# Three low halves of the key and value weights formed by GpSimd

### What does this kernel compute?

```python
def reference(x, ...):
    h = rms_norm(x, attn_norm[l])
    proj = h @ w_in[l]                     # 2048 columns of x into u, q, keys, values, gates
    u, q, kc, vc, ks_, vs_, kw, vw, gates = jnp.split(proj, IN_SPLITS, axis=-1)
    y_ssm = s5_glu(u, ...)                 # diagonal complex scan over 256 tokens, then a gated unit
    y_nsa = nsa_mixer(q, kc, vc, ks_, vs_, kw, vw, gates, ...)
    x = x + jnp.concatenate([y_ssm, y_nsa], axis=-1) @ w_out[l]
    h = rms_norm(x, ffn_norm[l])
    x = x + swiglu(h, w_ffn_gate[l], w_ffn_up[l], w_ffn_down[l])
    return rms_norm(x, final_norm)
```

### What was edited?

Halves 29, 31 and 33 join the list of halves whose low part GpSimd forms; GpSimd does so behind its decay table, in that order. VectorE's calls for these halves stay in the program text, where `lo` returns at once for halves that are GpSimd's. TensorE waits for them on GpSimd's semaphore.

```diff
 EARLY_LOWS = ()
 POOL_LOWS = (27,)
-LO_ON_POOL = EARLY_LOWS + POOL_LOWS
+LATE_LOWS = (29, 31, 33)
+LO_ON_POOL = EARLY_LOWS + POOL_LOWS + LATE_LOWS
...
             pool.wait_ge(c_done, 1)
             step.then(nc.gpsimd.tensor_copy(decay[:], cols[:, 2, :].unsqueeze(2).broadcast_to([P, PAIRS, OWN])))
             nc.gpsimd.memset(decay[:, :, 0:1], 0.0).then_inc(decay_done, 1)
+            for n in LATE_LOWS:
+                lo(n)
 
             slot_used(pool, given_up(20))
             pool.wait_ge(bias_out, 16)
```

### What did one profiled run look like?

One profiled execution on the slowest core, in us unless ns is written; L12 is line 12 of the kernel. 1 busy time (PEld: TensorE's weight loads), 2 busy tenths in 40 slices (PEclk: granted clock), 3 DMA queues, 4 the chain that ended last, 5 costly groups with the idle time before them and its releaser, 6 DMA issues.

```text
span 629.4 us, 8766 instructions; the slowest of 8 cores (626.3 to 629.4 us)
## 1 busy us (share of the span) xinstructions
PE 450.2 (72%) x3824; PEld 231.5 (37%) x3824; DVE 163.8 (26%) x275; ACT 116.6 (19%) x205; POOL 113.7 (18%) x173
## 2 busy tenths in 40 slices
PE   3999989998795698766666666665565656656655
PEld 3999978796374343322121221221121100000000
DVE  4878759999390521000000000000000000000000
ACT  5836663442222332000000000000000100000000
POOL 5889987830020000000000000000000000000000
PEclk9999989999997798755555555555655755555556
DMA  7999959999999999999999999999999999999993
GB/s 231 337 327 314 330 163 312 340 314 307 337 325 331 339 343 337 336 339 339 330 333 344 341 342 336 329 345 339 343 341 331 341 337 343 343 343 341 337 338 126
DMA packets 30607, 203.04 MB, mean 323 GB/s; under 512 B 3665, under 2 KB 4625, under 8 KB 7144
## 3 DMA queue, kind: packets, MB, share of 16 engines
q1 hardware_dynamic: 29624, 201.29, 95.1%
q0 software_dynamic: 256, 0.56, 0.3%
q10 hardware_dynamic: 688, 0.62, 0.3%
HBM read 201.61 MB, written 0.85 MB: 322 GB/s over the span
## 4 chain that ended last, share of the span: by engine, by line
DMA 60%; PE 15%; DVE 9%; POOL 8%; issue 4%; ACT 3%; SPq 1%; DVEq 0%; POOLq 0%; ACTq 0%
DMA ring<-stream 58%; PE ps L1318 14%; POOL tmp L476 3%; DVE part L966 2%; DVE low L966 2%; DMA ring<-ends 2%; POOL ang L476 2%; POOL w_t L476 1%; DVE bu L966 1%; ACT up L683 1%; DVE agg L1092 1%; PE ps L1321 1%; POOL rows_f L476 1%; POOL pow_in L476 1%; DVE bu L1250 1%
## 5 line engine op out<-in xcount | busy, mean ns | idle before, releaser
L1318 PE MATMUL ps<-ring,h_t 128*32 128x256 f32 x1408 | 155.0, 592 | 89.6 <-DMA ring<-stream 88.0
L1318 PEld LDWEIGHTS ps<-ring,h_t 128*32 128x32 f32 x1408 | 51.8, 151 | 186.6 <-DMA ring<-stream 127.0
L1318 PE MATMUL ps<-ring,ff_t 128*32 128x512 f32 (+1 forms) x360 | 82.3, 1011 | 50.2 <-DMA ring<-stream 50.2
L1318 PE MATMUL ps<-h_parts,w_hi 128*128 128x256 f32 x512 | 70.7, 292 | 0.2 <-ACT w_hi L683 0.2
L1318 PEld LDWEIGHTS ps<-h_parts,w_hi 128*128 128x128 f32 x512 | 66.4, 197 | 3.9 <-ACT w_hi L683 1.6
L966 DVE TENSOR_TENSOR ff<-ps,sg 128x128 f32<-128x128 f32 x11 | 3.2, 291 | 245.9 <-ACT sg L954 245.9
L966 DVE TENSOR_TENSOR low<-ring,w_hi 128x1024 fp32r<-128x1024 f32 x39 | 52.4, 1350 | 8.1 <-ACT w_hi L683 7.3
L1318 PEld LDWEIGHTS ps<-ring,ff_t 128*32 128x32 f32 x360 | 9.4, 138 | 122.5 <-DMA ring<-stream 88.8
L954 ACT ACTIVATE sg<-ps 128x128 f32<-128x128 f32 x11 | 3.1, 278 | 242.2 <-PE ps L1318 242.2
L683 ACT ACTIVATE w_hi<-ring 128x1024 fp32r<-128x1024 f32 x40 | 41.3, 1052 | 35.0 <-PE ps L1318 32.6
L1318 PE MATMUL ps<-h_parts,low 128*128 128x256 f32 x256 | 37.2, 289 | 2.3 <-DVE low L966 2.3
(11 more groups left out here) (219 smaller groups left out, 380.5 us busy)
## 6 DMA issues: line engine op xcount, KB each, us to landing
ring<-stream SPq DMA_DIRECT2D x183, 1024.0 KB, 32.9
ring<-ends SPq DMA_DIRECT2D x6, 512.0 KB, 12.1
xt<-xt SPq DMA_DIRECT2D x4, 512.0 KB, 9.6
b_sb<-b SPq DMA_DIRECT2D x4, 512.0 KB, 10.4
bias_copies<-bias_sb ACTq DMA_DIRECT2D x1, 576.0 KB, 16.9
c_sb<-c SPq DMA_DIRECT2D x1, 512.0 KB, 13.2
bt<-bias_copies POOLq DMA_DIRECT2D x4, 128.0 KB, 9.2
gate_w<-gatew SPq DMA_DIRECT2D x1, 384.0 KB, 8.2
```

The lines of the kernel that those rows point to most:

```text
L1318: return nc.tensor.matmul(o, a, b, start=start, stop=stop)
```

### What were the times without the change?

| | |
|---|---|
| time, median of 3 runs | 630.38 us (629.24 to 630.86) |
| time of the profiled execution | 631.17 us |
| its span, slowest of 8 cores | 629.4 us (cores 626.3 to 629.4 us) |
| PE, DVE, ACT, POOL busy | 450.2, 163.8, 116.6, 113.7 us |
| DMA | 203.04 MB, mean 323 GB/s; stream queue 95.1% of 16 engines' span |
| chain that ended last | DMA 60%, PE 15%, DVE 9%, POOL 8%, issue 4%, ACT 3% |

### What was predicted before the run?

The prediction took the weight stream, its DMA engines already occupied, as the bound, so that a shorter VectorE chain wins only idle share, 0.3 to 1 us. 630.4 less about 0.5 gave 629.9 us, range 628.4 to 631.4 us.

### Faster or slower?

Change in run time: +0.51%.

| | before | after |
|---|---|---|
| time, median | 630.06 us | 633.34 us |
| ratio | | 1.0051, 95% interval 1.0037 to 1.0066 |
| span, slowest core | 629.4 us (core 5) | 631.2 us (core 2) |
| VectorE's four products of the old state, all cores | 1.42 us | 5.12 to 5.14 us |
| stream, 140 to 160 us, mean of 8 cores | 311 GB/s, DMA share 0.975 | 260 GB/s, DMA share 0.805 |

The change made the kernel slower by 3.3 us. The weight stream has one hole of about that size: 20 us at 260 instead of 311 GB/s lack what 20 x (1 - 260/311) = 3.3 us of the stream carry. That the two numbers are equal is partly chance: in the profiled executions the mean span of the eight cores grew by 1.9 us only, from 627.7 to 629.6 us.

What follows compares the result with a forecast made beforehand.

Steps and rivals of the forecast that it cites:

- VectorE's chain would become shorter: Between about 137 and 160 us: three subtractions of 1.22 us leave VectorE for GpSimd, 3.7 us in sum.
- the states, the readout and the gated unit some 3 us earlier: Behind VectorE's chain, whose readout began at 160.67 us: these were expected some 3 us earlier, ring slots up to 3 us.
- the halves on GpSimd come in time: Half 29 ready near 139.4 us, just when TensorE asks; halves 31 and 33 about a microsecond ahead of use.
- a DMA share near 1 shows a stream that does not depend on this stretch: Weight stream, shares 1.02 (140 to 145 us) and 0.97 (155 to 160 us): it was not waiting for compute.
- only the idle share could be won: DMA engines already occupied: a few hundredths of some 25 us left idle after 140 us, 0.3 to 1 us.
- The way to the slower side: TensorE waits 1.2 us at each moved half, slots come late, the transfer queue runs dry: 632.5 us; slower, chance 0.06.

### Why was the prediction wrong?

**Main cause.** The prediction had 629.9 us, with a range of 628.4 to 631.4 us, because VectorE's chain would become shorter; the change took 633.3 us, 3.3 us more than the kernel before. It lost them because GpSimd's subtractions, which read SBUF, stop VectorE's operations that have both inputs in SBUF. The low half of a weight piece is formed by one such subtraction. The four products with which VectorE forms the old state, right beside GpSimd's subtractions for halves 29 and 31, took 5.1 us instead of 1.4 us on every core. That delays everything behind them, the release of the ring slot (the 1 MB buffer) that half 31's tile gives up included, and the weight stream runs dry for want of it. Shown apart from the move itself: with no half moved and two subtractions added on GpSimd whose result nobody reads the kernel took 634.4 instead of 630.9 us, and with as much GpSimd time spent on fills, which read nothing, 630.5 us.

**The step that failed: "the states, the readout and the gated unit some 3 us earlier".** The prediction took VectorE's remaining operations at their old durations and subtracted 3 x 1.22 us. Measured, VectorE won 3.7 us, and lost 3.7 us at the products and 2.1 us more at half 32 (3.34 instead of 1.20 us). The readout of the states began 26.6 us behind VectorE's last chunk sum, its operation ahead of the old state, in the change (core 2) and 24.1 us in the kernel before (core 5): 2.4 us later, not 3 us earlier. The trace before already showed the hold on core 5. GpSimd's half 27 ran from 131.24 to 133.66 us, and of two small operations over SBUF tiles beside it the first took 0.59 us, until 133.81 us, and its twin 0.28 us. The chain of waits there shows it thus:

```profile
133.22 0.10 DVE bu L966
133.31 0.42 issue
133.73 0.29 DVE bu L966
```

Here the hold looks like idle time of no cause, because the chain counts only the start of the first operation; the records of the single operations show a longer instruction, as in the change. The Trainium skill, "SBUF — State Buffer", section "Who interferes with whom", states it: a VectorE instruction with two SBUF inputs contends with a GpSimd instruction that reads SBUF, "not with one that only writes it". The added subtractions and the fills agree with it. The same page of the Trainium skill, section "Summary: rules for kernel authors", says that of two such instructions the second to issue blocks until the first is finished; the trace agrees (held product over at 140.25 us, half 29 at 139.97 us), and in the other direction too: GpSimd's half 33, issued during VectorE's second scan, took 3.20 us, where halves 27 and 29 took 2.4 us.

**Right: the halves on GpSimd come in time.** TensorE never waited for GpSimd. On core 2 half 29 was ready 0.3 us before TensorE took it, half 31 9.5 us and half 33 4.5 us before. TensorE waited 3.6 us for half 30, which VectorE formed late.

**Wrong: that a DMA share near 1 shows a stream that does not depend on this stretch.** The prediction took it that only the idle share could be won and gave the slower side a chance of 0.06. The share says that the queue was not empty, not how much it held. Between two issues the queue had to last over a gap of 6.6 us in the kernel before, and did. The change made that gap 11.0 us; the queue lasted 9.7 us of them, thinning at the end, and the share fell to 0.30 for 5 us. The ring slot of half 31's tile came free 4.4 us later, counted from the last chunk sum. Of these, 2.6 us had arisen when TensorE took up half 30 (8.45 instead of 5.89 us behind the last chunk sum), which is the hold less the half taken away; the other 1.8 us came behind it, where 12 matmuls took 5.6 us at a clock that had fallen during the idle time, instead of 3.2 us. With that idle time filled by other matmuls they took 3.2 us, but the kernel was not measurably faster (634.1 and 634.5 us), so the clock is a part of the delay and not shown to be a part of the loss.

**The way to the slower side.** The prediction also named a way to a slower kernel: TensorE waits for GpSimd at each of the three halves, slots come free later, the transfer queue runs dry, 632.5 us. The last link was right and the size not far off, 2.1 us against 3.3 us. The first link was wrong, as TensorE waited for VectorE, so the nearness of the size is in part luck. Moving only half 33 gave 631.3 against 630.9 us, no difference that can be told; moving only 29 and 31 gave 633.9 us, so most of the loss lies with the two that run beside the old state.

### What carries over to other kernels?

Before work goes from VectorE to GpSimd, list which VectorE operations will run beside it and where their inputs lie. In this kernel those with both inputs in SBUF stood still until the GpSimd operation that reads SBUF had ended; those with an input in PSUM or with one input, and those beside a GpSimd that only writes, went on. And a bandwidth-bound stream is safe only as far as its queue reaches: compare the megabytes in the queue with the longest gap between issues, not the DMA share with 1.

### What did the runs show of the hardware?

- The hold goes by instruction (the change, core 2). Between two back-to-back GpSimd subtractions one waiting VectorE operation got through, and the next waited for the whole second one: 1.92 and 2.62 us for products of 0.41 us. GpSimd's second subtraction took 2.58 instead of 2.40 us.
- A VectorE scan with both inputs in SBUF is held too: with only half 33 moved, the scan that started while GpSimd read took 4.49 instead of 2.28 us.
- VectorE's reductions, with one input in SBUF, were not held: in the change the two ahead of the products took 1.15 us with GpSimd reading over the second of them, as in the kernel before. Nor were two products with one input in PSUM, 0.42 and 0.41 us from 132.19 to 132.94 us, while GpSimd's half 27 ran from 131.91 to 134.32 us.
- TensorE's granted clock fell during 3.6 us of idle time (0.61 from 145 to 146 us; the idle time ended at 146.78 us). It stayed at its lower level, 1.2 GHz, until 152 us (0.50 in each microsecond), though TensorE had then work without a gap; 12 matmuls of 512 columns took 5.6 instead of 3.2 us. In the kernel before, 1.1 us of idle time ahead of the same matmuls left it at 1.00.
